# The memory keys and values of a hybrid decoder layer: their projection moved into the retention stage

**Trace summary.** How to read it: one execution, slowest core, us unless ns; L and a number is a source line. 1 busy time by engine, 2 the same in 40 slices (tenths; PEclk the granted TensorE clock), 3 DMA queues, 4 the chain that set the end, 5 groups by cost and what they waited for, 6 DMA issues and landing times.

```text
span 2558.7 us, 50748 instructions; the slowest of 8 cores (2543.2 to 2558.7 us)
## 1 busy us (share of the span) xinstructions
PE 2478.8 (97%) x17984; PEld 1655.2 (65%) x17984; DVE 1317.6 (51%) x2642; ACT 718.5 (28%) x1561; POOL 268.6 (10%) x404
## 2 busy tenths in 40 slices
PE   6999999999999997999999999999999999999996
PEld 2488888676666453666666645757667575775762
DVE  2357777753222542555555458544544454454456
ACT  1354545332111123632222115202112021221224
POOL 1011111100000120100000200000000010000015
PEclk9999999999999998999999999999999999999998
DMA  9975656545785978765454881534435263443543
GB/s 163 189 154 161 150 150 133 117 67 93 133 163 110 172 134 145 127 114 114 88 115 82 167 204 17 95 63 81 78 67 80 43 108 67 79 68 68 88 96 148
DMA packets 69585, 287.34 MB, mean 112 GB/s; under 512 B 7200, under 2 KB 10400, under 8 KB 59744
## 3 DMA queue, kind: packets, MB, share of 16 engines
q0 software_dynamic: 49792, 210.49, 49.3%
q1 hardware_dynamic: 19552, 73.61, 8.0%
HBM read 445.78 MB, written 39.32 MB: 190 GB/s over the span
## 4 chain that ended last, share of the span: by engine, by line
PE 88%; DMA 5%; DVE 2%; issue 2%; ACT 1%; POOL 0%; DVEq 0%; ACTq 0%; POOLq 0%
PE ps L862 23%; PE ps L612 14%; PE ps L912 13%; PE ps L659 10%; PE ps L569 5%; PE ps L537 5%; PE ps L672 2%; PE ps L837 2%; PE ps L513 2%; PE ps L775 2%; DMA arena<-w_out 2%; PE ps L710 2%; DMA arena<-xT_pre 2%; DMA arena<-ckT 1%; PE ps L502 1%
## 5 line engine op out<-in xcount | busy, mean ns | idle before, releaser
L862 PE MATMUL ps<-arena 128*128 128x288 bf16 x4704 | 577.2, 286 | 0.0
L862 PEld LDWEIGHTS ps<-arena 128*128 128x128 bf16 x4704 | 460.2, 98 | 116.8
L918 ACT ACTIVATE arena<-ps 128x288 f32<-128x288 f32 (+6 forms) x683 | 294.4, 438 | 830.0 <-PE ps L862 388.8
L612 PE MATMUL ps<-arena 128*128 128x288 bf16 x3472 | 430.5, 286 | 6.7 <-ACT arena L918 5.8
L612 PEld LDWEIGHTS ps<-arena 128*128 128x128 bf16 x3472 | 339.0, 98 | 98.2 <-issue 9.0
L912 PE MATMUL ps<-arena 128*128 128x512 bf16 x1584 | 343.0, 379 | 1.1 <-DVE arena L1622 1.1
L912 PEld LDWEIGHTS ps<-arena 128*128 128x128 bf16 x1584 | 154.8, 98 | 187.2 <-issue 1.5
L1706 DVE TENSOR_TENSOR arena<-arena,ps 128x288 f32<-128x288 f32 x252 | 111.0, 452 | 295.4 <-PE ps L862 294.5
L659 PE MATMUL ps<-arena 128*128 128x512 bf16 (+1 forms) x1536 | 255.1, 327 | 4.7 <-ACT arena L979 4.7
L1622 DVE TENSOR_TENSOR arena<-arena,ps 128x512 f32<-128x512 f32 x216 | 147.3, 686 | 151.9 <-PE ps L912 151.7
L659 PEld LDWEIGHTS ps<-arena 128*128 128x128 bf16 x1536 | 129.6, 98 | 121.8 <-issue 6.0
(11 more groups left out here) (200 smaller groups left out, 2567.5 us busy)
## 6 DMA issues: line engine op xcount, KB each, us to landing
arena<-w_gu POOLq DMA_DIRECT2D x88, 512.0 KB, 6.5
arena<-w_mix POOLq DMA_DIRECT2D x32, 1024.0 KB, 10.4
arena<-w_ret POOLq DMA_DIRECT2D x8, 2048.0 KB, 18.9
arena<-state SPq DMA_DIRECT2D x16, 1024.0 KB, 6.1
st_s<-arena SPq DMA_DIRECT2D x16, 1024.0 KB, 12.0
arena<-w_fd POOLq DMA_DIRECT2D x11, 896.0 KB, 14.5
arena<-mB SPq DMA_DIRECT2D x16, 576.0 KB, 5.0
arena<-w_rg POOLq DMA_DIRECT2D x8, 1024.0 KB, 10.3
```

The source lines that it names most:

```text
L612: y = t.matmul(in_parts(dst), w[:, k, :], src[:, :, k, p * 32:p * 32 + 32], start=opens and k == 0, stop=k == 7, skip_group_check=not opens)
L862: y = t.matmul(dst[:, 0:QT], w[:, k, :], src[:, k, :], start=opens and k == 0, stop=k == 7, skip_group_check=not opens)
L918: return a.activation(dst, src, AF.Copy)
```

**Old kernel.**

| | us |
|---|---|
| median of 3 runs | 2564.79 |
| the runs | 2563.1, 2564.79, 2667.82 |
| the profiled execution, time | 2560.19 |
| its span, slowest core (5) | 2558.7 |
| spans of the cores | 2543.2 to 2558.7 |
| TensorE busy in the span | 2478.8 (97%) |
| VectorE busy | 1317.6 (51%) |
| ScalarE busy | 718.5 (28%) |
| GpSimd busy | 268.6 (10%) |
| mean granted TensorE clock | 0.991 |

**Task.**

```python
mk_p = (mem_prompt @ w_mem_k[l]).reshape(bp, N_MEM, M_HEADS, M_HEAD_DIM)   # outputs, and the keys and
mv_p = (mem_prompt @ w_mem_v[l]).reshape(bp, N_MEM, M_HEADS, M_HEAD_DIM)   # values of branch C
...
h = x @ w_in                       # gates | A: u, v | B: q, k, v, g | C: q
ya = _spatial_gate(u, layer_norm(gelu(v)), p['sgu_w'], p['sgu_b']) @ p['w_proj_a']
o, s_fin = _retention(rotary(q), rotary(k), v, ret_s0)
yb = (silu(g) * group_norm(o)) @ p['w_proj_b']
yc = _mem_attend(qm, mem_k, mem_v) @ p['w_proj_c']   # samples: each its own cached keys and values
merged = gates[0] * ya + gates[1] * yb + gates[2] * yc
x1 = layer_norm(ALPHA * x + merged @ p['w_out'])
y = layer_norm(ALPHA * x1 + (silu(x1 @ w_gate) * (x1 @ w_up)) @ w_down)
```

**Patch.** The memory projection is no longer a stage of its own. Each of the 8 heads of the retention gets, in the step of its tile 6, a block of 256 columns (four of keys, four of values): 32 products into one bank, a copy in f32 by ScalarE and one in bf16 by VectorE, both stored to DRAM by SyncE. The bf16 copies come back from DRAM before the transposes. The memory tokens and the first block's weights are asked for after the weights of head 1, each later block's one step after the block before it has been computed.

In the space and in the queues that this leaves, all eight query weights are asked for during the last two second gates, the first two sets of the samples' keys right behind them, and the first two u weights in the middle of the rows of v. The query units begin with the eight sample units of 128 columns; the four rounds of samples' scores stand after units 9, 11, 16 and 21 (they stood after 15, 18, 21 and 23). Two VectorE operations on all tokens (`token_s2`, `token_s4`) move from the start of the query stage into the u stage.

The retention's output is multiplied by its gate in four quarters of a pair of column blocks, each as soon as its part of the gate is there, instead of in two wholes at the end of a unit, and ScalarE waits for the quarter that it overwrites.

```diff
-    w_mem = din("w_mem", [4, 128, 16, 512])
+    w_mem = din("w_mem", [8, 128, 16, 256])
...
+    mkv = nc.dram_tensor("mkv", [2, 128, 2, 1024], BF16, kind="Internal").ap()
...
-        memT = bf(14576, 2048).rearrange("p (k m) -> p k m", k=16)
-        wkp = [[bf(a, 2048).rearrange("p (k n) -> p k n", k=8) for a in pair]
-               for pair in ((43248, 21744), (39152, 41200), (23792, 16624), (35056, 37104))]
-
-        def wkp_of(j, k):
-
-            return wkp[j][k // 8][:, k % 8, :]
-
-        mst = [f32(19696 + i * 1024, 1024).rearrange("p (t n) -> p t n", t=2) for i in range(2)]
+        memT = bf(47344, 2048).rearrange("p (k m) -> p k m", k=16)
+        wkv = bf(49392, 2048).rearrange("p (k n) -> p k n", k=16)
+        mst = f32(51440, 512).rearrange("p (t n) -> p t n", t=2)
+        mbs = bf(51952, 256).rearrange("p (t n) -> p t n", t=2)
...
-        q_units = ([(c, gi) for c in (6, 7) for gi in (2, 0, 1)] + [(c, 2) for c in range(6)]
-                   + [(c, gi) for c in range(6) for gi in (0, 1)])
-        q_units = q_units[0:10] + q_units[12:14] + q_units[10:12] + q_units[14:]
-        score_at = {15: 0, 18: 1, 21: 2, 23: 3}
+        q_units = [(c, 2) for c in range(8)] + [(c, gi) for c in range(8) for gi in (0, 1)]
+        score_at = {9: 0, 11: 1, 16: 2, 21: 3}
+        MEM_STEP = 6
...
+                it = item(step, 0)
+                if it and it[1] == MEM_STEP:
+                    h = it[0]
+                    t.wait_ge(*mem_in[0])
+                    t.wait_ge(*wkv_in[h])
+                    p = ring_v.take(t, "mkv", (h,), (c_dve, ("kv", h)))
+                    for mt in range(2):
+                        for k in range(16):
+                            x = t.matmul(p[:, mt * 256:(mt + 1) * 256], memT[:, k, mt * 128:(mt + 1) * 128], wkv[:, k, :],
+                                         start=k == 0, stop=k == 15)
+                    x.then_inc(*c_pe("mkv", h))
...
-            def mem_rows(j):
-                t.wait_ge(*wkp_in[j][0 if j == 0 else 1])
-                for mt in range(2):
-                    p = ring.take(t, "mkv", (j, mt), (c_dve, ("kv", j, mt)))
-                    for k in range(16):
-                        x = t.matmul(p, memT[:, k, mt * 128:(mt + 1) * 128], wkp_of(j, k), start=k == 0, stop=k == 15)
-                    x.then_inc(*c_pe("mkv", j, mt))
-
             t.wait_ge(*wv_in[0][0])
             for i in range(NT):
                 va_row(0, i)
-            t.wait_ge(*mem_in[0])
-            mem_rows(0)
             t.wait_ge(*wv_in[1][0])
             for i in range(NT):
                 va_row(1, i)
-            mem_rows(1)
-            mem_rows(2)
-            mem_rows(3)
-            t.wait_ge(*c_dve["kv", 1, 1])
+            t.wait_ge(*kb_in[0])
...
-                        a.wait_ge(*m_dve[freed[0], freed[1] + m, GIS[-1]])
+                        a.wait_ge(*m_dve[freed[0], freed[1] + m, half if freed[0] == "rm" else GIS[-1]])
...
+                if it and it[1] == MEM_STEP:
+                    h = it[0]
+                    if h:
+                        a.wait_ge(*mst_out[h - 1])
+                    a.wait_ge(*c_pe["mkv", h])
+                    copy(mst, bank("mkv", h).rearrange("p (t n) -> p t n", t=2)).then_inc(*c_act("ms", h))
...
+                if it and it[1] == MEM_STEP:
+                    h = it[0]
+                    if h:
+                        v.wait_ge(*mbs_out[h - 1])
+                    v.wait_ge(*c_act["ms", h])
+                    v.tensor_copy(mbs, bank("mkv", h).rearrange("p (t n) -> p t n", t=2)).then_inc(*c_dve("kv", h))
...
+            def joined(g, j, name, what, made, kept, m, half):
+
+                for p in range(2):
+                    v.wait_ge(*m_pe[made, g, j, p])
+                    v.wait_ge(*m_act[kept, g, j, p])
+                    y = sigma_part(g, m, half, p)
+                    v.tensor_tensor(y, y, in_parts(bank(what, g, j, p)), ALU.add).then_inc(*m_dve(name, g, j, p))
...
-            def ret_times_gate(m):
-
-                sigma_ready("r", m, 2)
-                v.wait_ge(*bT_act[m // 2, NOWN - 1])
-                v.scalar_tensor_tensor(bT[:, m, :], bT[:, m, :], gnc[:, m:m + 1], sigma("r", m), ALU.mult, ALU.mult
-                                       ).then_inc(*m_dve("rm", m, GIS[-1]))
+            def ret_times_gate(m, half):
+
+                y = bT[:, m, :].rearrange("p (i n) -> p i n", n=128)[:, :, half * 64:half * 64 + 64]
+                v.scalar_tensor_tensor(y, y, gnc[:, m:m + 1], sigma_part("r", m, half), ALU.mult, ALU.mult
+                                       ).then_inc(*m_dve("rm", m, half))
+
+            def ret_unit(j, following):
+
+                joined("r", j, "c11", "gb", "p2", "e1", 0, 0)
+                v.wait_ge(*bT_act[j, NOWN - 1])
+                v.wait_ge(*m_act["s11", "r", j])
+                ret_times_gate(2 * j, 0)
+                joined("r", j, "c22", "ga", "p7", "e5", 1, 1)
+                gate_sums(*following)
+                joined("r", j, "c12", "gc", "p3", "e2", 1, 0)
+                v.wait_ge(*m_act["s22", "r", j])
+                ret_times_gate(2 * j + 1, 1)
+                v.wait_ge(*m_act["s12", "r", j])
+                ret_times_gate(2 * j + 1, 0)
+                v.wait_ge(*m_act["s21", "r", j, 1])
+                ret_times_gate(2 * j, 1)
...
+                ret_unit(j, ("r", j + 1) if j < 7 else ("g1", 0))
...
-            mem_kept(1)
-            mem_kept(2)
-            mem_kept(3)
-            v.wait_ge(*c_pe["kT", 1])
             v.wait_ge(*cvs_out[0])
             v.wait_ge(*cvs_out[1])
+            v.wait_ge(*va_act["vb", VA_LAST])
             token_s1("g0")
-            token_s2("g0")
-            token_s4("g0")
-            v.wait_ge(*c_act["qm", 5, 2])
+            v.wait_ge(*c_act["qm", 7, 2])
...
+                if s == 2:
+                    token_s2("g0")
+                if s == 4:
+                    token_s4("g0")
...
+            g.dma_start(out=memT, in_=memT_d[:, :, :]).then_inc(*mem_in(0))
+            g.dma_start(out=wkv, in_=w_mem[0]).then_inc(*wkv_in(0))
...
+                it = item(step, 1)
+                if it and it[1] == MEM_STEP and it[0] < 7:
+                    h = it[0]
+                    g.wait_ge(*c_pe["mkv", h])
+                    g.dma_start(out=wkv, in_=w_mem[h + 1]).then_inc(*wkv_in(h + 1))
...
+            def keys(r):
+                if r >= 2:
+                    g.wait_ge(*c_pe["sb", r - 2])
+                for j in range(4):
+                    g.dma_start(out=kTb[r % 2 * 4 + j], in_=ckT[4 * j + r]).then_inc(*k_in[r % 2](r, j))
...
-                elif j == 7:
-                    mem_load(0, 1)
-                    for hf in range(2):
-                        mem_load(1, hf)
-                    mem_load(2, 0)
+                else:
+                    for c in ((0, 1), (2, 3))[j - 6]:
+                        query_load(c)
                 g.wait_ge(*m_pe["b", 2 * j + 1, GIS[-1]])
                 if j < 6:
                     branch_in("b", j + 2)
-                elif j == 6:
-                    mem_load(0, 0)
                 else:
-                    g.dma_start(out=memT, in_=memT_d[:, :, :]).then_inc(*mem_in(0))
-                    mem_load(2, 1)
-                    for c in (6, 7):
+                    for c in ((4, 5), (6, 7))[j - 6]:
                         query_load(c)
+            for r in range(2):
+                keys(r)
...
-                    for hf in range(2):
-                        mem_load(3, hf)
+                    u_load(0)
+                    u_load(1)
...
-            g.wait_ge(*c_pe["mkv", 2, 1])
-            keys(0)
-            g.wait_ge(*c_pe["mkv", 3, 1])
-            g.wait_ge(*mst_out[0][2])
-            g.wait_ge(*mst_out[1][3])
-            g.wait_ge(*a_dve["vb", VA_LAST])
-            keys(1)
-            u_load(0)
-            u_load(1)
-            values(0)
             keys(2)
-            values(1)
             keys(3)
-            for b in range(2, 5):
+            for b in range(5):
...
+                if hf:
+                    cols = slice(h % 4 * 256, h % 4 * 256 + 256)
+                    s.wait_ge(*c_act["ms", h])
+                    s.dma_start(out=(mv_o if h >= 4 else mk_o)[:, cols].rearrange("(t p) n -> p t n", p=128), in_=mst
+                                ).then_inc(*mst_out(h))
+                    s.wait_ge(*c_dve["kv", h])
+                    s.dma_start(out=mkv[h // 4, :, :, cols], in_=mbs).then_inc(*mbs_out(h))
...
+            s.wait_ge(*mbs_out[7])
+            s.dma_start(out=kb, in_=mkv[0]).then_inc(*kb_in(0))
+            s.dma_start(out=vp, in_=mkv[1]).then_inc(*vp_in(0))
```

More of the change, by code:

```diff
@@ L237, in build_program @@
         kTb = [bf(a, 1024).rearrange("p (k m) -> p k m", k=8)
-               for a in (22000, 23024, 24048, 25072, 26096, 27120, 19952, 20976)]
+               for a in (22000, 23024, 24048, 25072, 14576, 15600, 19952, 20976)]
```

(84 more changed lines are left out.)

**Estimate beforehand.** The prediction took TensorE to bound every stage the change touches, so only waits could be won. Its terms, 0 - 14 - 6 + 7 + 2 + 4, made about -7 us: 2557 us, range 2542 to 2574 us.

**Effect.** The edit cost 0.7% of the run time.

The changed kernel takes 2582.14 us (median of 6 runs) where the kernel before took 2563.43 (6 runs beside it): slower by 18.7 us, ratio 1.007 with a 95% interval of 1.0059 to 1.0081. The forecast was 2557 us, 7 us faster. The span of the profiled execution is 2580.9 us on the slowest core (core 2), against 2558.7. In some runs of every kernel the cores of one die or of both ran at a lower granted clock and the time was longer: the medians hold such runs, the ratios and their intervals leave them out (the early ask with the late cast then keeps three runs of seven).

The account below looks back on a forecast made before the run.

Parts of the forecast that it names:

- TensorE bounds the stages, so moving the products saves nothing: Rows' stage and retention: the projection leaves 27.6 us in the one, costs about 28 us in the other; sum zero.
- The blocks' banks, which ScalarE and VectorE have to empty before the next v product, cost 2 us: Retention: each head's bank passes ScalarE and VectorE before the next v product, a loss of 2 us in all.
- The samples' keys, asked for earlier, no longer hold TensorE, which gives 14 us: Samples' keys: asked for a stage earlier, their 10.9 us of waits and the slow clock behind go, about 14 us.
- The gates by quarters give 6 us: Retention's gates: quarters should free ScalarE's copies, 5.8 us, entered in the sum as 6 us won.
- The first block waits some 7 us: Head 0: 2 MB more behind a busy DMA queue, 11 us after about 168 us, wanted at 172; stall some 7 us.
- VectorE's lag behind the rows of v shrinks and leaves TensorE a wait of 4 us: Queries: VectorE's lag in the norms shrinks, not wholly; TensorE waits 4 us after its first four short query units.
- The way to the other side: Norms still begin 16 us late, query stage starts almost as before, retention pays 28 us in full: 2573 us.

Follow-up runs that it names:

- the early ask with the late cast: Changed kernel, memory tokens and first block's weights asked for earlier, last v row's cast behind eight query units' copies: ratio 0.9961 to the kernel before.

**Why the prediction was wrong.**

The forecast was 7 us faster; the kernel became 18.7 us slower. **The main cause of the loss is one wait at the start of the retention.** The first block of the memory projection found its weights not there, TensorE stood for 19.3 us, and the 32 products behind the wait took 5.67 us at a lower clock where a block takes 3.65: 21.3 us in all. When the two loads were only asked for 16 and 10 us earlier (counted from the first product of the retention), as soon as the places they land in were free and while the DMA engines were running out of work (in the kernel before these engines move nothing from 127 to 137 us), that wait was gone and the whole kernel fell by 18.4 us, level with the kernel before (ratio 0.9998).

Point by point:

- *TensorE bounds the stages, so moving the products saves nothing: right, within 1 us.* 27.6 us left the rows' stage (four blocks of 6.9) and 27.9 us (eight blocks of 3.49 from first product to the next product) came back in the retention.
- *The blocks' banks, which ScalarE and VectorE have to empty before the next v product, cost 2 us: the size was right, the place was not.* The trace has 1.8 us of such waits (2.1 with the loads asked for earlier), but they stand ahead of the blocks, some 0.3 us each, for a bank that ScalarE is still reading. Behind a block nothing waits. That the sum fits is luck.
- *The samples' keys, asked for earlier, no longer hold TensorE, which gives 14 us: right.* The 10.9 us of waits are gone, and with them the slow clock behind them (granted clock 0.70 and 0.87 in the last two stretches of the queries before, 975 to 985 and 985 to 999 us), which cost 3.2 us there: two groups of 32 score products at 1.90 us instead of 1.06, and 32 products of a query unit at 8.56 us instead of 7.08.
- *The gates by quarters give 6 us: right in kind, a little high.* The stretch fell by 5.1 us; alone on the kernel before, the quarters gave 3.8 us (ratio 0.9985).
- *The first block waits some 7 us: this is the step that failed.* The mechanism was named rightly (2 MB more behind a busy queue), the size was a third of the truth: 21.3 us. The forecast had the 2 MB start at 168 us, where it took the queue to be empty, and land 11 us later at 185 GB/s, the mean of the stretch. Three parts of that were short. The last load in that queue, head 1's weights, landed at 171.4 us even in the kernel before, so 168 was 3.4 us early. In the changed kernel it landed at 176.5 us, 5.1 us later again, 2.0 of them because it was asked for that much later. And the next 2 MB took 17.1 us more, to 193.6: about 123 GB/s (2.1 MB in 17.1 us, by the landings). TensorE wanted the block at 174.6 us. The mean of 185 GB/s, like the busy share of 0.91, was that of all queues together, and the retention's state loads and stores in the other queue took their part of it: from 176 to 193 us GpSimd's queue moved 1.84 MB and SyncE's 1.27 MB. The Trainium skill, "DMA: Bandwidth & Descriptors", section "Queues, rings and completion order", says that each DMA engine takes turns between the queues that have work for it, packet by packet. The trace agrees: from 180 to 193 us, with a 1 MB state load in the one queue (asked for at 180.5 us) and the memory's loads in the other, SyncE's queue moved 1.02 MB and GpSimd's 1.35. When the memory's loads were put ahead of head 1's weights in the queue, the wait moved with the order: 1.8 us at the block, 6.7 us at head 1, and 10.5 us less in all.
- *VectorE's lag behind the rows of v shrinks and leaves TensorE a wait of 4 us: the second step that was too small.* The first half was right: the norms now began 5.7 us after the first row of v (core 5), where they had begun 20.6 us after it. A store that held ScalarE for 11.9 us before held it for 6.9, and VectorE behind it for 4.2; at 3.35 us for the norms of a row against 3.45 for its products VectorE could hardly make that up, and its last norm ended some 10 us after the last row of v. But I counted only the lag and not what stood in ScalarE's program between the norms and the queries. The cast of the last row waited for the last norm until 947.08 us, and the copies of the first four queries, which free TensorE's banks, stood behind it: a wait of 9.0 us, and 3.0 us more at a lower clock. With that one cast moved behind the copies of eight query units the wait was gone and the kernel with the early asks fell by a further 9.5 us, to a ratio of 0.9961 of the kernel before.

The two mis-sized terms are 14.3 us (21.3 for 7) and 8 us (12 for 4), 22.3 of the 25.7 us between forecast and result. Of the other 3.4 us the gates are 0.9 (5.1 for 6), and 2.5 stay open. In the slowest cores' traces three more stretches were longer, the start, the u products with the gates of A and C, and the output with the feed-forward, by 2.0, 3.2 and 1.9 us. The u stretch differs by more than that between the cores of one kernel (447.6 to 454.0 us before, 449.3 to 455.7 in the changed kernel), so it is not shown to be the change's.

The way to the other side that the forecast named (the norms begin as late as before, the query stage starts where it did, 2573 us) was not what happened: the norms began early.

With both waits taken away the kernel was 10 us faster than the kernel before (0.39%), with the same products in another stage. The forecast's own sum without its two waits of 7 and 4 us gives 18 us, so 8 us are missing there too. The retention, the rows and the queries together gave 12.4 us (12 forecast) and the gates 5.2 (6). The rest went in stretches for which the forecast had no term: on the slowest cores the start, the u stretch and the output with the feed-forward were 0.5, 2.8 and 4.3 us longer. In the last of them TensorE waited 3.0 us for the feed-forward's weights; in the kernel before no core waited more than 0.6 us for them. Three cores of the same run had no such wait and took 1106.2 to 1107.0 us, like the kernel before (1105.5 to 1107.3), and whether the change brings that wait is open.

**What to carry to other kernels.**

Here a load that was put at the end of a queue landed when the bytes ahead of it had gone, at the rate that the other queue left it. To size such a wait, take the landing of the last load already in that queue from its issue row (171.4 us here, not 168), and a rate from loads of that queue in that stretch, and not the mean of all queues. Before a load is added, look whether the place it lands in is free while the DMA engines stand idle; in this kernel asking 10 to 16 us earlier was worth 18 us. And when work that filled a gap is moved away, follow the order of each engine's program behind the gap: one cast that waited for another engine held up copies that had nothing to do with it.

**What the runs showed of the hardware that was not expected.**

- Two loads of 1 MB asked for within 4 us of each other landed in 7.4 us (the queue of SyncE) and 50.4 us (GpSimd's queue, with 5 MB ahead of it); with nothing ahead of it in the queue, GpSimd's took 10.8 us. The DMA engines' busy share said nothing of it: 0.91 at 185 GB/s and 0.92 at 164 GB/s in the same stretch of the two kernels.
- A wait cost more than its length. From 180 to 193 us, inside the 19.3 us wait, the granted clock was 0.50, the lower of its two levels (1.2 of 2.4 GHz), in the 5.6 us behind it 0.63, and 32 products took 5.67 us, not 3.65. After 9.0 us of idling 96 products took 13.47 us, and after 8.0 us 12.19, not 10.5.
